# A hybrid attention and recurrence encoder layer with routed experts: one program block for all stages, keys and values projected first, and output weights split inside the first attention step

**Profile.** One profiled execution on the slowest core, in us unless ns is written; L12 is line 12 of the kernel. 1 busy time (PEld: TensorE's weight loads), 2 busy tenths in 40 slices (PEclk: granted clock), 3 DMA queues, 4 the chain that ended last, 5 costly groups with the idle time before them and its releaser, 6 DMA issues.

```text
span 1316.3 us, 21849 instructions
## 1 busy us (share of the span) xinstructions
PE 1196.2 (91%) x5939; PEld 1010.2 (77%) x5939; DVE 889.8 (68%) x1113; ACT 851.7 (65%) x1018; POOL 287.1 (22%) x263
## 2 busy tenths in 40 slices
PE   3999999973999999994799999999999999999962
PEld 3988888972788888883688888888888887887851
DVE  5574556333466766756688875676788888888864
ACT  6437888453556666554477765565687777877762
POOL 1000000013122222312122332322233224333320
PEclk9999999965999999997799999999999999999996
DMA  5251110066134322343699979778999999999985
GB/s 190 97 216 40 40 40 16 0 241 173 46 96 119 100 84 84 102 174 125 257 399 378 384 294 341 264 271 285 360 402 386 381 374 389 375 384 365 391 308 211
DMA packets 68999, 302.06 MB, mean 229 GB/s; under 512 B 12172, under 2 KB 22925, under 8 KB 44387
## 3 DMA queue, kind: packets, MB, share of 16 engines
q1 hardware_dynamic: 51138, 262.97, 51.5%
q0 software_dynamic: 17824, 38.66, 11.8%
HBM read 264.57 MB, written 44.43 MB: 235 GB/s over the span
## 4 chain that ended last, share of the span: by engine, by line
PE 45%; DMA 17%; issue 5%; DVE 4%; POOL 3%; POOLq 2%; ACT 1%; SPq 0%; DVEq 0%; ACTq 0%
PE ps L1996 16%; DMA h_dram<-y_sb,ix_y 13%; PE ps L1234 8%; PE ps L2032 8%; PE ps L1190 4%; PE ps L1163 2%; POOL ix_x L1899 2%; PE ps L1174 2%; PE ps L1983 1%; PE ps L1214 1%; POOLq L1825 1%; DMA ex<-u_dram,ix_x 1%; PE ps L1185 1%; DMA raw_w_gate<-h_dram 1%; PE ps L2018 1%
## 5 line engine op out<-in xcount | busy, mean ns | idle before, releaser
L2165 DVE TENSOR_TENSOR d_lo<-raw_w_down,d_hi 128x2048 fp32r<-128x2048 f32 x62 | 139.3, 2288 | 49.3 <-ACT d_hi L2066 49.3
L2165 DVE TENSOR_TENSOR g_lo<-raw_w_gate,g_hi 128x2048 fp32r<-128x2048 f32 x64 | 143.8, 2288 | 28.7 <-ACT g_hi L2066 28.7
L2165 DVE TENSOR_TENSOR u_lo<-raw_w_up,u_hi 128x2048 fp32r<-128x2048 f32 x64 | 143.9, 2289 | 11.6 <-ACT u_hi L2066 11.6
L2066 ACT ACTIVATE g_hi<-raw_w_gate 128x2048 fp32r<-128x2048 f32 x64 | 119.1, 1909 | 8.5 <-issue 8.5
L595 PE MATMUL pj<-h_hi,w_hi 128*128 128x432 f32 x336 | 123.3, 367 | 0.1
L595 PE MATMUL pj<-h_lo,w_hi 128*128 128x432 f32 x336 | 120.6, 359 | 0.0
L595 PE MATMUL pj<-h_hi,w_lo 128*128 128x432 f32 x336 | 120.2, 358 | 0.0
L2066 ACT ACTIVATE u_hi<-raw_w_up 128x2048 fp32r<-128x2048 f32 x64 | 119.0, 1906 | 1.0 <-DMA raw_w_up<-in_w_up 1.0
L1996 PE MATMUL ps<-g_hi,ex_hi 128*128 128x512 f32 x280 | 112.8, 403 | 3.6 <-DVE ex_lo L2181 2.8
L2066 ACT ACTIVATE d_hi<-raw_w_down 128x2048 fp32r<-128x2048 f32 x62 | 115.1, 1906 | 0.0
L1996 PE MATMUL ps<-u_hi,ex_hi 128*128 128x512 f32 x280 | 113.5, 405 | 0.0
(11 more groups left out here) (298 smaller groups left out, 2698.7 us busy)
## 6 DMA issues: line engine op xcount, KB each, us to landing
raw_w_gate<-in_w_gate SPq DMA_DIRECT2D x64, 1024.0 KB, 9.9
raw_w_up<-in_w_up SPq DMA_DIRECT2D x64, 1024.0 KB, 9.9
raw_w_down<-in_w_down SPq DMA_DIRECT2D x64, 1024.0 KB, 11.3
k_win<-k_dram POOLq DMA_DIRECT2D x20, 384.0 KB, 5.6
w_raw<-in_w_in SPq DMA_DIRECT2D x14, 512.0 KB, 4.0
late_dram<-a_g SPq DMA_DIRECT2D x11, 512.0 KB, 6.5
xh<-in_x SPq DMA_DIRECT2D x10, 512.0 KB, 3.4
h_dram<-xh SPq DMA_DIRECT2D x10, 512.0 KB, 2.7
```

Source lines behind the costliest of these rows:

```text
L2066: act.activation(hi[c][:, :], raw[c][:, :], ACT.Copy).then_inc(hi_done, 1)
L2165: dve.tensor_tensor(lo[c][:, :], raw[c][:, :], hi[c][:, :].bitcast(F32), ALU.subtract).then_inc(lo_done, 1)
```

**Starting point.**

- median of 3 runs: 1324.88 us (1324.48 to 1325.52)
- the profiled execution: 1318.01 us, its span 1316.3 us
- busy, share of the span: PE 91%, DVE 68%, ACT 65%, POOL 22%
- last product of the projection starts: 268.57 us
- first scores of step 0, of step 1: 313.32 us, 336.93 us
- PE busy in 60 to 95, in 95 to 125, in 125 to 250 us: 35.0 of 35, 30.0 of 30, 125.0 of 125 us
- PE busy in 276 to 301, in 301 to 313 us: 17.20 of 25, 0.00 of 12 us
- PE busy in 470 to 550 us (attention steps): 78.92 of 80 us
- POOL operations of 128x512 in an attention step: 1.28 us each

**Computes.**

```
h = concatenate([meta, x]); u = rmsnorm(h, ln_mix_g)
q, k, v, xr, yg = split(u @ w_in)                 # 512, 128, 128, 512, 512 columns
q, k = partial_rope(q), partial_rope(k)           # the first 16 of each 64 features turn
attn = windowed_gqa(q, k, v, sink)                # 8 heads, 2 key/value heads
xc = depthwise_conv(xr, conv_w) + conv_b
rec = (rglru(xc, forward) + rglru(xc, backward)) * gelu(yg)
h = h + concatenate([rmsnorm(attn, g_attn), rmsnorm(rec, g_rec)]) @ w_out
h = h + routed_experts(rmsnorm(h, ln_ffn_g))      # top 2 of 8 in the best of 4 groups
out = rmsnorm(h, ln_final_g)[16:]
```

**Patch.**

`keys` is gone as a stage, and all stages are in one block; buffers of `mix` lie at hand-set places in memory that the projection has done with, and each first use of such a place waits on a semaphore of the work that used it before. The semaphores of the projection are cleared by SyncE in the drain of `mix`, and the experts start behind a semaphore that follows. Keys and values are the first two feature tiles. The keys are rotated on VectorE, with the partner rows brought by DMA in place of a product with a permutation matrix, and stored, and the values are turned on TensorE, under the projection of the branch tiles. The last pass of the recurrence is taken out of its loop and interleaved with the rotation of the first queries. The output weights are loaded in two halves of four 512 KB pieces once the projection is done (their raw buffers lie over its operands), and split on ScalarE and VectorE ahead of, in and behind step 0 of `mix`; the rows `x` and the gain of the expert normalisation come after them. The squares of the recurrence output are summed block by block in the steps: a square on ScalarE, a sum over feature tiles on VectorE, a product with a vector of ones on TensorE and a copy out on ScalarE ahead of the product with V. Two operations of each step move from GpSimd to VectorE (query times cosine, low part of the recurrence output). The first down weights of the experts are requested after the last router product, in place of the start of the drain.

```diff
-            keys(nc, sem, a, k_pre, v_pre, yg, k_dram, v_tok, v_meta, wo_hi, wo_lo, rstd_rec, ident, eps_t)
-            rec = yg[:, :, META:COLS]
...
+            early, cleared_later = ExitStack(), []
+            def early_sem(name):
+                cleared_later.append(early.enter_context(nc.semaphore(name)))
+                return cleared_later[-1]
+            projected = project(nc, early_sem, sem, block, mk, ps, a, feat, k_pre, v_tok, v_small, ident, eps_t, iota_e, list_dram, h2_dram,
+                                late_dram, k_dram)
...
+            recycled = sem("recycled")
+            last = mix(nc, mixer, sem, block, at, ps, a, projected, cleared_later, recycled, q_pre, rec, k_dram, v_tok, v_small, ident, eps_t, iota_e,
+                       counts, h2_dram, u_dram, list_dram)
+            early.close()
...
+    X0 = 2
+    XT = X0 + FT
...
+        pool.wait_ge(xn_done, done(NB))
+        pool.dma_start(k_cos, a["cos"]).then_inc(k_tables_in, 16)
+        pool.wait_ge(x_turned, done(NB))
+        pool.dma_start(k_sin, a["sin"]).then_inc(k_tables_in, 16)
+        pool.memset(k_alt, 0.0).then_inc(k_alt_cleared, 1)
+        pool.wait_ge(fills, 3)
+        for at in (META, META + P + REAL):
+            pool.dma_start(k_dram[:, :, :, at:at + P].bitcast(F32), zeros[:, 0:4 * P].rearrange("p (g h c) -> p g h c", g=2, h=2)
+                           ).then_inc(k_stored, 16)
+        pool.wait_ge(proj_out, 2 + 2 * NCH)
+        pool.wait_ge(k_alt_cleared, 1)
+        for own, other in ROTATED:
+            pool.dma_start(k_alt[own:own + TURN, :], k_pre[other:other + TURN, :]).then_inc(k_swapped, 16)
+        pool.wait_ge(v_turned, 1)
+        for at in (0, (NB + 1) * P):
+            pool.memset(v_tok[:, at:at + P], 0.0).then_inc(v_padded, 1)
+        for part, (k, ready) in enumerate(((k_hi, k_hi_done), (k_lo, k_lo_done))):
+            pool.wait_ge(ready, 1)
+            for g in range(2):
+                for half in (slice(0, HD), slice(HD, P)):
+                    for dst, src in ((slice(0, META), slice(0, META)), (slice(META + P, META + P + REAL), slice(META, COLS))):
+                        pool.dma_start(k_dram[half, g, part, dst].bitcast(F32), k[g * HD:(g + 1) * HD, src].bitcast(F32)
+                                       ).then_inc(k_stored, 16)
...
+            for f, dst in enumerate((k_pre, v_pre)):
+                n = 2 * c + f
+                act.wait_ge(proj_done, n + 1 + 2 * NCH)
+                act.activation(dst[:, c * CH:(c + 1) * CH], ps[:, FIRST_BANKS[c][f], 0:CH], ACT.Copy).then_inc(proj_out, 1)
+                if n >= 2 * NCH - 2:
+                    split_w(f + 2, f, 1)
+        for ft in range(FT):
+            f = X0 + ft
+            for c in range(NCH):
+                evacuate(f, f % 2, c, put_xr(ft))
+            if ft < FT - 1:
+                split_w(f + 2, f % 2, f // 2 + 1)
+            if ft == 0:
+                act.wait_ge(k_summed, 1)
+                act.wait_ge(k_sin_done, 1)
+                act.activation(k_hi[:, :], k_cos, ACT.Copy).then_inc(k_hi_done, 1)
+                act.wait_ge(v_turned, 1)
+                act.activation(v_tok[:, P:(NB + 1) * P], ps[:, 2:5, :].rearrange("p b c -> p (b c)")[:, 0:REAL], ACT.Copy
+                               ).then_inc(v_out, 1)
+                act.activation(v_small[:, :], ps[0:META, 5, 0:P], ACT.Copy).then_inc(v_out, 1)
+        act.wait_ge(lam_step, LAM_STEPS)
+        act.wait_ge(fill_dma, 32 + 16 * ROWS // P)
+        act.wait_ge(k_stored, K_STORES)
...
+    def last_outputs(act):
+        f = FTILES - 1
+        act.wait_ge(proj_done, NCH * f + 3 + 2 * NCH)
+        act.activation(feat[:, 2 * FT - 1, 2 * CH:3 * CH], ps[:, (NCH + 2) % 2, 0:CH], ACT.Copy).then_inc(proj_out, 1)
+        act.wait_ge(proj_out, NCH * (XT + FT) + 2)
+        act.activation(feat[:, FT - 1, :], feat[:, FT - 1, :], ACT.Gelu_apprx_tanh).then_inc(gelu_done, 1)
+    def drive(dve, k, d):
+        n = 2 * k + d
+        dve.wait_ge(ix_done, n + 1)
+        dve.wait_ge(s_done, n + 2)
+        dve.tensor_tensor(i_g[:, :], i_g[:, :], r_g[:, :], ALU.mult).then_inc(u_done, 1)
...
+        split_w(2, 0)
+        split_w(3, 1)
+        dve.wait_ge(k_tables_in, 32)
+        dve.wait_ge(proj_out, 2 + 2 * NCH)
+        dve.tensor_tensor(k_cos, k_pre[:, :], k_cos, ALU.mult).then_inc(k_cos_done, 1)
+        dve.wait_ge(k_swapped, 16 * len(ROTATED))
+        dve.tensor_tensor(k_sin, k_alt, k_sin, ALU.mult).then_inc(k_sin_done, 1)
+        dve.wait_ge(k_sin_done, 1)
+        dve.wait_ge(k_cos_done, 1)
+        dve.tensor_tensor(k_cos, k_cos, k_sin, ALU.add).then_inc(k_summed, 1)
+        for ft in range(FT):
+            if ft < FT - 1:
+                split_w(X0 + ft + 2, ft % 2)
+            if ft == 0:
+                dve.wait_ge(k_summed, 1)
+                dve.wait_ge(k_hi_done, 1)
+                dve.tensor_tensor(k_lo[:, :], k_cos, k_hi[:, :].bitcast(F32), ALU.subtract).then_inc(k_lo_done, 1)
+            convolve(ft)
...
+        decayed(FT - 1, 0)
+        drive(dve, FT - 1, 0)
+        scan(dve, FT - 1, 0)
+        decayed(FT - 1, 1, last=True)
...
+        for f in range(X0, XT):
+            tile(f, f % 2)
+            if f == X0:
+                pe.wait_ge(proj_out, 2 + 2 * NCH)
                 for b in range(NB):
...
+                    pe.transpose(ps[:, 2 + b // 4, (b % 4) * P:(b % 4 + 1) * P],
+                                 v_pre[:, META + b * P:META + (b + 1) * P], ident[:, :])
+                pe.transpose(ps[0:META, 5, 0:P], v_pre[:, 0:META], ident[:, :]).then_inc(v_turned, 1)
+        pe.wait_ge(v_out, 2)
+        with pe.Fori(0, FT) as k:
+            for d in range(2):
+                gate_products(k, d)
+                tile(2 * k + XT + d, d)
...
+        sp.wait_ge(projected["proj_out"], projected["PUT"] - 2)
         swap_q(0)
-        sp.dma_start(sink[:, :], a["sink"][0].partition_broadcast(P)).then_inc(sink_in, 16)
-        load_x(0, 0)
-        for dst, src in ((g_ffn[:, :], a["ln_ffn_g"][0].partition_broadcast(P)),
-                         (router[:, :, :], a["router"]), (rbias[:, :], a["rbias"][0].partition_broadcast(P)),
-                         (before[:, :], a["before"]), (g_col[:, :], a["ffn_col"])):
+        sp.wait_ge(*projected["proj_done"])
+        for n in range(4):
+            load_wo(n)
+        sp.wait_ge(v_meta_cleared, 1)
+        sp.wait_ge(*projected["v_out"])
+        for h in range(HEADS):
+            g = h // 4
+            sp.dma_start(v_meta[h * META:(h + 1) * META, h * HD:(h + 1) * HD],
+                         v_small[:, g * HD:(g + 1) * HD]).then_inc(v_meta_in, 16)
+        sp.wait_ge(*projected["rec_done"])
...
+                for n in range(4, KD):
+                    sp.wait_ge(wo_lo_done, n - 3)
+                    load_wo(n)
+                sp.wait_ge(wo_lo_done, 5)
+                load_x(0, 0)
+                sp.wait_ge(wo_lo_done, 6)
+                load_x(1, 1)
+                sp.wait_ge(wo_lo_done, 7)
+                sp.dma_start(g_ffn[:, :], a["ln_ffn_g"][0].partition_broadcast(P)).then_inc(g_ffn_in, 16)
...
+                for one in cleared_later:
+                    sp.sem_clear(one)
+                sp.sem_inc(recycled, 1)
+            if b1 is not None:
+                outer(b1, 1 - s)
+            if t is None and b1 is None:
+                sp.wait_ge(logits_done, NB + 1)
                 for c in range(2):
                     prefetch("w_down", 2, c)
...
+        pool.wait_ge(*projected["k_stored"])
+        window(0, 0)
+        keys(0, slice(WIN, KEYS), slice(0, META), k_meta_in[0])
+        pool.wait_ge(*projected["proj_done"])
+        pool.memset(v_meta[:, :], 0.0).then_inc(v_meta_cleared, 1)
+        pool.wait_ge(*projected["rec_done"])
+        keys(1, slice(WIN, KEYS), slice(0, META), k_meta_in[1])
...
-            pool.wait_ge(r_hi_done, t + 1)
-            pool.tensor_tensor(r_lo[:, :, :], rec[:, :, bass.ds(t * P, P)], r_hi[:, :, :].bitcast(F32),
-                               ALU.subtract).then_inc(r_lo_done, 1)
...
+                    pe.wait_ge(projected["proj_out"], projected["PUT"])
...
+            rec_ssq(t)
             pe.wait_ge(meta_packed, t + 1)
             pe.transpose(ps_o[:, 0:P], meta_p[:, :], ident[:, :]).then_inc(meta_turned, 1)
         def times_v(t):
+            if isinstance(t, int) and t == 0:
+                pe.wait_ge(v_meta_in, 16 * HEADS)
+                pe.wait_ge(*projected["v_out"])
+                pe.wait_ge(*projected["v_padded"])
+            pe.wait_ge(ssq_r_out, t + 1)
...
+            if isinstance(b, int) and b == 0 and i == 0:
+                pe.wait_ge(wo_lo_done, FT * part + FT)
...
+        def rec_ssq(t):
+            pe.wait_ge(r_sum_done, t + 1)
+            pe.matmul(ps_o[:, P:P + 1], r_sum[:, :], ones[:, 0:1], start=True, stop=True).then_inc(ssq_r_done, 1)
...
+            act.activation(r_sq, rec[:, :, bass.ds(t * P, P)], ACT.Square).then_inc(r_sq_done, 1)
...
```

(122 more changed lines are left out.)

1209 lines of the change are left out of this document (548 added, 661 removed).

**Outcome.** New time over old: 0.9868, so faster.

The changed kernel takes 1304.54 us (median of 13 runs, 1299.85 to 1319.4); beside it, the kernel before takes 1323.44 us (13 runs, 1317.99 to 1330.24). The ratio is 0.9868, with an interval of 0.9839 to 0.9896: 17.5 us faster, or 1.3%, between 13.8 and 21.3. The profiled execution took 1303.63 us, with a span of 1301.9 us.

A forecast was written before the change was run, and what follows sets the result against it. PE bounds projection and attention steps, a serial chain across program blocks the stretch between. -34 us to step 1, +5 us in the steps, +2 us for semaphores and down weights sum to -27 us: 1298 us, range 1287 to 1311 us.

The forecast's parts named there:

- The stretch up to step 1: Projection end to step 1's first scores: most of the serial chain goes, step 1 starts near 303 us, 34 us earlier.
- What moves to DVE stays off the path: Attention steps: query cosine, low part and sum, some 0.6 us each on DVE, cost nothing as DVE has room.
- The sum of squares: Attention steps: the extra product and the copy ahead of the product with V cost 0.5 us a step, 5 us in all.
- Clearing semaphores and later down weights, 2 us: Drain of `mix` to the experts: clearing semaphores there and requesting the down weights later give back 2 us.
- An expert stage that stays as it is: Expert stage: unstated assumption that its time doesn't change; the forecast sum has no term for it.

**Why the prediction of 27 us faster was right in direction and 9 us too hopeful.**

The main cause of the gain of 17.5 us is that the rotation, split and storing of the keys, and half of the output weights, now run under work that was there anyway. Before, a chain stood between the projection (last product at 268.57 us) and the first scores (313.32 us). After, the stores of the keys are issued at 81 to 90 us, and step 1 scores at 302.38 us instead of 336.93. With the rotation and stores of the keys alone put back behind the last recurrence, in the same single block, step 1 started 32.5 us later and the kernel took 1333.45 us, slower than before the change. With all the weights alone put ahead of step 0, step 1 started 13.6 us later and the kernel took 1319.55 us, as much as before (ratio 0.9982, 0.9952 to 1.0013). With both it started 46.0 us later, 4.8 of them by a product at half clock. So the overlap of the keys is worth the most. The effects of the two are more than the 34.55 us gained, as the kernel before already overlapped keys and weights with each other. The boundaries of the program blocks were not taken away alone: in the kernel before no engine works in 269.5 to 272.6 us and in 300.6 to 301.2 us, so 3.7 us of the 34.55 show as theirs, and at most some 16 us with the loads (6.7 and 5.6 us) that stand behind them.

The measured 1304.54 us lies in the forecast range of 1287 to 1311 us. But "faster" was given 0.94 and "the same" 0.03, and with a threshold of 2% the measured 1.3% counts as the same. The forecast of 27 us was itself only 2.0%, so 0.94 was far too sure.

**The stretch up to step 1: right.** The prediction reckoned 34 us less up to the first scores of step 1, from a projection that ends at 271.5 us, a recurrence that ends at 280 us and 23.6 us of step 0 behind it, with the weights hidden. Measured: 269.52 us, scores that flow from 279.4 us, 23.0 us from there to step 1 at 302.38, and 34.55 us less. The first two scores run at 272.79 already, but gain nothing: their maxima are taken by DVE, which is in the recurrence until 278.8 us.

**"What moves to DVE stays off the path": this step failed.** It was argued from busy time: DVE was busy 55.7 of 80 us, PE 78.9, so there was room. The room was in the wrong place. At the end of each step DVE does the counts of the router, the query cosine, the sine, their sum, the normalised rows and the low parts of the queries one after the other, and the next scores wait for the last of them. One more operation of 0.69 us in that row makes PE wait 0.64 us more in each step, which no part of the step gives back. Of the other two operations that DVE took on, the low part of the recurrence output (0.69 us) and the sum over feature tiles (1.08 us where 0.6 was reckoned), the first costs the step nothing: with it still on DVE and the cosine and the squares gone, a step was no longer than before. With the cosine alone back on GpSimd the wait was gone and a step took 28.2 to 28.3 us instead of 28.8 to 28.9. GpSimd does it for nothing: before the change it was busy 23 of 80 us with both operations that moved.

**The sum of squares: right in size.** 0.5 us a step was reckoned for its product and copy ahead of the product with V. With the cosine on GpSimd and all of the sum of squares left out a step took 27.8 us, so it costs 0.4. Together that is 1.0 us a step where 0.5 was forecast; the steps in the middle took 28.8 to 28.9 us, and 27.9 before. Over steps 1 to 8 the loss was 8.7 us instead of 5: some 7.2 us from eight steps at 0.9 more than before, and 1.5 us more in one step of 30.4 us. In that one the clock granted to TensorE fell to half for a short time. Window of the kernel after (length, then busy us of PE, PEld, DVE, ACT and POOL, granted clock, DMA share, GB/s):

```profile
440.00:450.00 10.00, 9.32 (x56) 8.51 (x56) 6.99 (x14) 3.31 (x8) 3.91 (x4) 0.83 0.59 185
```

The fall begins right behind first scores that had waited 0.68 us for the low parts of the queries. The kernel with the keys put back and the one with all weights ahead have such a step too, of 30.43 and 30.46 us, with a clock of 0.83 in the 10 us around it and the same wait of 0.68 us ahead; the kernel before and the two kernels with the cosine on GpSimd, which lack that wait, have none in steps 2 to 9. So the wait may cost these 1.5 us too. That isn't shown: the kernel with the down weights moved and the one with keys and weights both put back have the wait and no such step behind it.

**"Clearing semaphores and later down weights, 2 us": near in size by luck, as the mechanism is another.** The loss between step 9 and the experts is 3.1 us, and all of it is one DMA: the scatter of the last list entries takes 6.68 us instead of 3.02, as the load of the down weights is requested 0.8 us before it starts. With that load put behind the first rows, the scatter landed in 3.0 us and the stretch took 73.21 us, as before (73.25); no clearing of semaphores shows in it. The Trainium skill says in "DMA: Bandwidth & Descriptors", section "Issuing engines are not separate DMA queues", that transfers started by different engines run on the same 16 DMA engines and interleave. The trace agrees: the scatter was issued by GpSimd and the load by SyncE, and the one took 3.7 us more beside the other. Moving the load did not help the kernel (1308.25 us), since the gate weights behind it then arrived late: 2.5 of the 3.1 us came back in the next expert block.

**An expert stage that stays as it is: this step failed too.** It was taken for granted. One undisturbed iteration of the experts, from the copy of one block's rows to that of the next, as windows of the kernel before and then of the kernel after (columns as in the window above):

```profile
808.41:826.49 18.08, 18.08 (x85) 14.95 (x84) 11.47 (x8) 10.55 (x8) 3.75 (x4) 1.00 0.98 337
```

```profile
786.74:804.91 18.17, 18.17 (x85) 14.99 (x84) 12.02 (x8) 10.56 (x8) 4.71 (x4) 1.00 0.94 326
```

The same 85 matmuls, PE without a gap, the clock full in both, and 18.17 us instead of 18.08. Over eight such iterations the products of the low weight parts with the high rows are the ones that got longer: their means are 397 to 398 ns instead of 392 to 393. The others moved by at most 4 ns, some of them down (high gate weights with high rows: 393 instead of 397). Over 34 iterations this makes some 2.7 us, and the kernels derived from the changed one have 18.17 us too. The cause is open: the buffers lie at other places in memory, but no run changed that alone.

The rest of the 8.4 us can't be put down to the change. PE's waits for the rows of an expert block, in 980 to 1250 us of the kernel before and in 960 to 1240 us of the kernel after (us in total, times, longest):

```profile
PE ps L1983 <- DMA ex<-u_dram,ix_x: 4.1, 4, 2.0
```

```profile
PE ps L2077 <- DMA ex<-u_dram,ix_x: 7.6, 5, 2.7
```

And the clock falls to half twice in these experts (at 988 and at 1179 us), where the kernel before has no such fall. But with all weights put ahead of step 0, and the same expert code, PE waited only 4.2 us for rows, the clock stayed up in the same stretch, and the stage took 684.9 us; with keys and weights both put back it took 694.3 us.

The sum of what is systematic: -34.6 for the start, +7.2 for the steps, +3.1 for the scatter, +2.7 for the experts, or -21.6 us. Measured were -17.5 us (-21.3 to -13.8). The rest, some 4 us, stays open. What the traces offer for it is the part that differs between executions of the same code: the waits for rows and the short falls of the clock above, and the clock at the start of the steps. In one execution the product with V of step 0 took 5.47 us at full granted clock, in another 10.34 us at half of it (1.2 GHz), and step 1 began 6.7 us later, 1.0 of it from before the first scores. In both, PE had been busy only in part during the 20 us before (12.0 and 12.5 us), waiting for maxima and exponentials. The Trainium skill says in "TensorE: Matmul & The Clock Gate", section "What's actually happening", that the throttled clock is the default and that activity releases it; the trace agrees in that the clock was below full in this thin stretch (0.67 in 280 to 290 us and 0.56 in 290 to 296 us, ahead of the product that ran at full clock). In how many executions of either kernel the product runs at half clock was not counted.

**What to carry to other kernels.**

When a stage stands between two dense ones, look for the earliest time at which its inputs exist and run it there; here the keys were ready by 81 us, and their rotation and stores were worth 32.5 us once they lay under the projection. Before moving an operation to an engine that "has room", find the chain on that engine that the bottleneck waits for, and put the operation outside it: 0.7 us at the end of a row cost 0.64 us a step with the engine idle for a quarter of the time (59.0 of 80 us busy). A large load requested just ahead of a small transfer on the path makes the small one late, and one put behind it makes the next user late, so count both.

**What the runs showed of the hardware.**

- A scatter of a few words per row went from 3.0 to 6.7 us beside a load of weights that another engine had issued.
- Loading the same key windows took 6.35 us in one kernel and, beside loads of weights and rows, 10.94 us in another, on the path both times.
- The granted clock of a single core isn't steady at high load: with PE busy 9.32 of 10 us it was 0.83, and the step took 1.5 us longer. Three of the kernels had such a step, each right behind a wait of 0.68 us. The same code passed the product with V of the first step at full or at half clock, in 5.47 or 10.34 us.
- Some of the matmuls of the expert stage, those with the low weight parts, took 392 to 393 ns before and 397 to 398 ns after, without a wait or a lower clock that the trace shows. This is unexplained.
